# Causal and band masks: a minimum on VectorE's probabilities instead of identity matmuls on the scores

### What is the reference?

```python
# A: dilated sliding window, (window, dilation) = (128,1), (512,4), (2048,16); n = 128 keys
s = einsum('brhnqd,brhnkd->brhnqk', qb, kk)      # a block of queries against its own and the previous block
band = (j >= i) & (j <= i + n)
s = where(band & ~first, s, -1e30)
p = softmax(s); o = p @ v                         # three groups merged by their denominators
# B: block-sparse attention, blocks of 256: the top 3 past blocks and the own block, causal
mask = okc[..., None] & (kpos <= pos)
p = softmax(where(mask, s, -1e30)); o = p @ v
# M: attention into 256 memory tokens, no mask
# then y = sum_i sigmoid(gate_i) * (o_i @ P_i); x += y @ w_out; x += relu(norm(x) @ w_up)^2 @ w_down
```

### What does the change do?

Scores are no longer masked. After the exponential, VectorE takes the minimum of the bf16 probabilities and a table that holds 3e38 where a key is allowed and 0 where it isn't. It works in place, on the first 128 columns of a diagonal tile of branch B and on the whole tile in branch A. The values wait for it. The step for tile i - 1 stands behind the scores of tile i in the common list, and LOOK goes from 2 to 3.

```diff
--- before.py
+++ after.py
@@ -22,10 +22,11 @@
 O3 = 2560
 DIL = (1, 4, 16)
 NEG = -30000.0
+KEEP = 3e38
 EPS = 1e-6
 NSLOT = 3
 NPT = 8
-LOOK = 2
+LOOK = 3
 SWAP = [m + 8 if m < 8 else m - 8 if m < 16 else m for m in range(32)]
 
 
@@ -78,7 +79,7 @@
     ik = np.arange(128)[:, None]
     qq = np.arange(256)[None, :]
     okA = np.where(qq < 128, ik <= qq, ik >= qq - 128)
-    pair = np.where(okA, 0.0, NEG).astype(np.float32)
+    pair = np.where(okA, KEEP, 0.0).astype(np.float32)
     cb = np.concatenate([ident, ones, pair, pair], axis=1).astype(bf)
     inv = (1.0 / (np.float32(500000.0) ** (np.arange(0, 16, 2, dtype=np.float32) / np.float32(16)))).astype(np.float32)
     ang = (np.arange(S, dtype=np.float32)[None, :] * inv[:, None]).astype(np.float32)
@@ -526,6 +527,9 @@
                 bank_left[b] = (("exp", t["score"]["id"]),)
                 t["pi"] = pi
                 cum += t["n"]
+            if 0 < i <= len(tiles) and (tiles[i - 1]["br"] == "A" or tiles[i - 1].get("diag")):
+                t = tiles[i - 1]
+                t["cut"] = add("cut", t=t, pT=t["pi"], of=t["score"]["id"])["id"]
             for t, pv in ends:
                 o = t["o"]
                 if t["br"] == "A":
@@ -838,7 +842,7 @@
 
 PE_SEMS = ("stat", "mk", "mv", "qk", "v", "score", "pv", "route", "bt", "qm", "gate", "mixp", "wo", "up", "down", "turn")
 ACT_SEMS = ("warm", "sqr", "ln", "rstd", "mk0", "mvt", "vt", "exp", "aln", "aexp", "qa", "qm0", "sig", "relu", "ocp")
-DVE_SEMS = ( "h", "mk1", "shuf", "cosm", "qk1", "acc", "fin", "afin", "kmr", "kmb", "gsb", "top", "pick", "qm1", "prod", "x", "outmul", "frec")
+DVE_SEMS = ("cut", "h", "mk1", "shuf", "cosm", "qk1", "acc", "fin", "afin", "kmr", "kmb", "gsb", "top", "pick", "qm1", "prod", "x", "outmul", "frec")
 POOL_SEMS = ("eps", "ropefill", "own0", "own", "ones0", "kmb0", "vmones", "bt0", "vones", "sinm", "qk0", "y1", "y", "u")
 DMA_SEMS = ("w0v", "cb", "gcol", "memload", "rope", "kmz", "stored", "aug_set0", "aug_set1", "aug_mq", "augz1", "augz2")
 
@@ -908,7 +912,6 @@
         ident = cb[:, 0:128]
         ones = cb[:, 128:256]
         pair = cb[:, 256:768]
-        caus = cb[:, 256:384]
         caus4 = cb[:, 256:384].rearrange("p (a t) -> p a t", a=1).to_broadcast([128, 4, 128])
         tmp = {"tmpA": tmpA, "tmpB": tmpB, "tmpC": tmpC}
 
@@ -1016,9 +1019,8 @@
                         w.all_of(s["bfree"])
                         d = t["d"]
                         for j, sub in enumerate(t["subs"]):
-                            e.matmul(bk[:, sub["col"]:sub["col"] + sub["nq"]], lhsT=key[:, sub["st"]:sub["st"] + 127 * d + 1:d],
-                                     rhs=q[:, sub["qp"]:sub["qp"] + sub["nq"]], start=j == 0, stop=False, skip_group_check=True)
-                        m = e.matmul(bk[:, 0:n], lhsT=ident, rhs=caus4 if d == 16 else pair[:, 0:n], start=False, stop=True, skip_group_check=True)
+                            m = e.matmul(bk[:, sub["col"]:sub["col"] + sub["nq"]], lhsT=key[:, sub["st"]:sub["st"] + 127 * d + 1:d],
+                                         rhs=q[:, sub["qp"]:sub["qp"] + sub["nq"]], start=j == 0, stop=j == len(t["subs"]) - 1, skip_group_check=True)
                     elif t["br"] == "B":
                         q, key = sets[t["u"] % 2][0:72, hd, :], sets[t["u"] % 2][0:72, 2 + hd, :]
                         w.wait_ge("qk%d" % hd, (l, t["u"], 0, t["qt"] if t["u"] == 0 else 3))
@@ -1027,8 +1029,6 @@
                             w.wait_ge("qa", (l, t["u"], hd, t["qt"]))
                         w.all_of(s["bfree"])
                         m = e.matmul(bk[:, 0:n], lhsT=key[:, t["kt"] * 128:(t["kt"] + 1) * 128], rhs=q[:, t["q0"]:t["q0"] + n], start=True, stop=True)
-                        if t["diag"]:
-                            m = e.matmul(bk[:, 0:128], lhsT=ident, rhs=caus, start=False, stop=True, skip_group_check=True)
                     else:
                         hm = t["hm"]
                         w.wait_ge("kmz", 0)
@@ -1046,6 +1046,8 @@
                     if t["ofirst"]:
                         w.all_of(o["bfree"])
                     w.wait_ge("exp", t["score"]["id"])
+                    if "cut" in t:
+                        w.wait_ge("cut", t["cut"])
                     p = pT[t["pi"]]
                     if t["br"] == "A":
                         v = vts[t["u"] % 2]
@@ -1208,7 +1210,16 @@
             accn = None
             for s in steps:
                 k, i = s["kind"], s["id"]
-                if k == "hmul":
+                if k == "cut":
+                    t = s["t"]
+                    n = t["n"] if t["br"] == "A" else 128
+                    p = pT[s["pT"]][:, 0:n]
+                    w.wait_ge("exp", s["of"])
+                    o, keep = p, pair[:, 0:n]
+                    if t["br"] == "A" and t["d"] == 16:
+                        o, keep = p.rearrange("p (a t) -> p a t", a=4), caus4
+                    e.tensor_tensor(out=o, in0=o, in1=keep, op=ALU.min).then_inc(sem["cut"], C.up("cut", i))
+                elif k == "hmul":
                     n, c, tt = s["n"], s["c"], s["tt"]
                     w.wait_ge("gcol", 0)
                     w.wait_ge("rstd", s["r"])
```

### What does the profiler show before the change?

How to read it: one execution, slowest core, us unless ns; L and a number is a source line. 1 busy time by engine, 2 the same in 40 slices (tenths; PEclk the granted TensorE clock), 3 DMA queues, 4 the chain that set the end, 5 groups by cost and what they waited for, 6 DMA issues and landing times.

```text
span 2130.6 us, 38291 instructions; the slowest of 8 cores (2120.8 to 2130.6 us)
## 1 busy us (share of the span) xinstructions
PE 2031.0 (95%) x12692; PEld 1028.2 (48%) x12692; DVE 1053.2 (49%) x1744; ACT 823.8 (39%) x1488; POOL 760.6 (36%) x683
## 2 busy tenths in 40 slices
PE   5889999999999999999979999999999999999997
PEld 2456665444444444444445666644444444444443
DVE  5745585334444444333586646743443533444437
ACT  4477855424223111111336786552242311111124
POOL 3514462423423333333244435434242333333330
PEclk9999999999999999999999999999999999999998
DMA  8110015634431222222232112264444122222214
GB/s 224 31 32 17 18 20 156 133 63 85 78 75 31 40 40 40 40 40 40 95 100 36 26 18 35 70 183 78 75 75 73 33 36 38 40 40 40 40 21 158
DMA packets 21788, 133.90 MB, mean 63 GB/s; under 512 B 2504, under 2 KB 4680, under 8 KB 14352
## 3 DMA queue, kind: packets, MB, share of 16 engines
q0 software_dynamic: 12816, 85.99, 22.6%
q1 hardware_dynamic: 8784, 45.47, 6.2%
HBM read 200.65 MB, written 16.78 MB: 102 GB/s over the span
## 4 chain that ended last, share of the span: by engine, by line
PE 83%; DVE 8%; issue 5%; ACT 2%; DMA 1%; POOL 1%; DVEq 0%; SPq 0%; ACTq 0%; POOLq 0%
PE ps L1121 20%; PE ps L1130 19%; PE ps L1092 15%; PE ps L1112 5%; PE ps L961 4%; PE ps L1103 4%; PE ps L1029 4%; PE ps L986 4%; PE ps L1070 2%; DVE hT L1217 1%; PE ps L936 1%; PE ps L972 1%; DVE tmpA L1233 1%; DVE xT_sb L1244 1%; DVE xT_sb L1327 1%
## 5 line engine op out<-in xcount | busy, mean ns | idle before, releaser
L1327 DVE TENSOR_TENSOR xT_sb<-ps,xT_sb 128x512 f32<-128x512 f32 (+1 forms) x584 | 397.9, 683 | 522.7 <-PE ps L1130 393.1
L1393 POOL TENSOR_TENSOR oT<-oT 128x512 bf16<-128x512 bf16 x256 | 270.9, 1059 | 630.1 <-ACT oT L1204 630.0
L1130 PE MATMUL ps<-oT,wr 128*128 128x512 bf16 (+1 forms) x2080 | 462.5, 377 | 13.1 <-DVE xT_sb L1327 13.1
L1121 PE MATMUL ps<-hT,wr 128*128 128x512 bf16 x2048 | 455.1, 379 | 1.3 <-DVE hT L1217 1.3
L1204 ACT ACTIVATE oT<-ps 128x512 bf16<-128x512 f32 x256 | 153.0, 598 | 660.3 <-PE ps L1121 654.4
L1185 ACT ACTIVATE xT_sb<-ps 128x512 bf16<-128x512 f32 (+1 forms) x624 | 326.8, 547 | 185.7 <-PE ps L1021 46.7
L1092 PE MATMUL ps<-hT,wr 128*128 128x512 bf16 x1536 | 363.1, 379 | 0.5 <-ACT xT_sb L1165 0.4
L1130 PEld LDWEIGHTS ps<-oT,wr 128*128 128x128 bf16 x2080 | 202.3, 98 | 258.7 <-issue 26.6
L1121 PEld LDWEIGHTS ps<-hT,wr 128*128 128x128 bf16 x2048 | 200.3, 98 | 242.0 <-issue 2.4
L961 PE MATMUL ps<-hT,wr 128*128 128x512 bf16 x768 | 220.8, 394 | 17.3 <-DVE hT L1217 9.6
L1092 PEld LDWEIGHTS ps<-hT,wr 128*128 128x128 bf16 x1536 | 149.7, 98 | 180.4 <-issue 2.9
(11 more groups left out here) (110 smaller groups left out, 1997.3 us busy)
## 6 DMA issues: line engine op xcount, KB each, us to landing
wr<-wstream POOLq DMA_DIRECT2D x42, 1024.0 KB, 8.6
wr<-wstream POOLq DMA_DIRECT2D x32, 960.0 KB, 8.1
wr<-wstream POOLq DMA_DIRECT2D x11, 768.0 KB, 7.1
xT_sb<-xT SPq DMA_DIRECT2D x16, 512.0 KB, 18.4
xT_sb<-xT SPq DMA_DIRECT2D x4, 2048.0 KB, 13.0
xspill<-xT_sb SPq DMA_DIRECT2D x4, 2048.0 KB, 7.2
xT_sb<-xspill SPq DMA_DIRECT2D x4, 2048.0 KB, 12.5
outT<-xT_sb SPq DMA_DIRECT2D x12, 512.0 KB, 2.6
```

The source lines that it names most:

```text
L1121: m = e.matmul(banks[s["bank"]][:, :], lhsT=wU[:, kc, s["j"] * 128:(s["j"] + 1) * 128], rhs=hT[:, kc, s["tt"] * 512:(s["tt"] + 1) * 512], ...
L1130: m = e.matmul(banks[s["bank"]][:, 0:s["n"]], lhsT=wD[:, jj, s["co"] * 128:(s["co"] + 1) * 128], rhs=uT[s["ui"]][:, jj, s["off"]:s["off"] ...
L1327: e.tensor_tensor(out=dst, in0=banks[s["bank"]][:, 0:n], in1=dst, op=ALU.add).then_inc(sem["x"], C.up("x", i))
L1393: e.tensor_tensor(out=uT[s["ui"]][:, s["j"], :], in0=r, in1=r, op=ALU.mult).then_inc(sem["u"], C.up("u", i))
```

### What were the times without the change?

| | |
|---|---|
| time, median of 3 runs | 2130.1 us |
| profiled execution, its own time | 2132.11 us |
| its span, slowest core (all: 2120.8 to 2130.6) | 2130.6 us |
| TensorE busy | 2031.0 us, 95% |
| VectorE busy | 1053.2 us, 49% |
| ScalarE busy | 823.8 us, 39% |
| GpSimd busy | 760.6 us, 36% |
| granted TensorE clock, mean of the cores | 0.986 to 0.992 |
| 128x512 fp32 sum with a PSUM operand on VectorE (L1327) | 683 ns each |
| 128x512 normalization step on VectorE (L1217, its largest form) | 906 ns each |
| waits of TensorE for ScalarE's exponentials (L1070 <- L1185) | 6.9 us, 15 times |

### Faster or slower?

Slower: a run takes 4.1% more time than it did.

The kernel after takes 2219.44 us (median of 4 runs, 2215.86 to 2221.19) against 2129.82 us for the kernel before, measured beside it: ratio 1.0413, 95% interval 1.0401 to 1.0426. It is slower by 4.1%, where 1% faster was forecast.

What follows compares the result with a forecast made beforehand. TensorE was taken to bound the kernel, busy 2031 of 2130.6 us. Removed matmuls gain 28 us, less 4 us of lost gain and 3 us of new delay at layer starts: 21 us, giving 2109 us, range 2097 to 2125.

Steps and rivals of the forecast that it cites:

- Removing 192 narrow and 80 wide matmuls gives 28 us, nearly all on the chain: Attention masks on TensorE: 192 matmuls holding 0.06 us and 80 holding 0.206 us, removed for a gain of 28 us.
- Values three tiles behind cost nothing, or win back up to 7 us of waits: Attention: the longer distance from scores to values was charged nothing and could recover about 7 us of waits for exponentials.
- The minima take 0.2 and 0.5 us or less, at most 78 us on an engine busy 49%: Masks on VectorE: 192 minima at 0.2 us and 80 at 0.5 us, estimated from fp32 additions, at most 78 us.
- 49% busy means room: VectorE: its busy share of 49% was set against at most 78 us of added minima.
- In the body of attention three tiles of distance hide a minimum; only the start of each layer pays, 7 us: Attention: about a tile more time covers one minimum; at layer starts, 4 us of gain lost and 3 us of delay.
- The strongest way to the other side was 2156 us, values held back behind VectorE's queue: Attention: minima queued behind waiting normalization or rotation steps hold back values, giving 2156 us; no separate chance given.
- 54 us of held-back values: Term of the 2156 us case: TensorE loses 0.2 us at each of 272 tiles, 54 us.

### Why was the prediction wrong?

**Main cause.** The change put 272 minima on VectorE, and they meet GpSimd. A minimum reads two operands from SBUF; when it starts while GpSimd computes the rotation, it ends only after GpSimd's instruction. That befell 68 of them: they took 1.04 us on average and ended 0.08 to 0.29 us behind GpSimd, and the other 204 took 0.27 us on average. The minima held VectorE for 119.9 us, against 70.8 us with GpSimd's rotation lightened, so 49 us was such lengthening. With the rotation lightened in both kernels the change cost 18 us instead of 88. The damage took two routes. In branch B the values waited for late minima. In branch A VectorE filled up: with minima that nobody waited for, each layer's stretch of branch A still took 116 us against 98.8 without any, and in a 60 us window there VectorE rose from 83% busy without masks to 91%. The Trainium skill, SBUF — State Buffer, section Who interferes with whom, says that a VectorE instruction with two SBUF inputs contends with a GpSimd instruction that reads SBUF; the trace agrees, with 1.18 us for a minimum under GpSimd's sum and 0.21 us for one beside none.

**The steps.**

- *Removing 192 narrow and 80 wide matmuls gives 28 us, nearly all on the chain.* Over-sized. Leaving every mask out at the same distance took the kernel from 2137.0 to 2125.4 us, 12 us. The forecast sum took the chain as all TensorE; in attention it also waits for VectorE's rotation and for output buffers, and with fewer matmuls those waits grew.
- *Values three tiles behind cost nothing, or win back up to 7 us of waits.* They cost: the longer distance alone, with the masks still on TensorE, took the kernel to 2137.0 us, 7 us more.
- *The minima take 0.2 and 0.5 us or less, at most 78 us on an engine busy 49%.* This is the step that failed first. They took 0.37 and 0.68 us on average, 119.9 us in all; without GpSimd's rotation beside them 0.22 and 0.40 us, within the estimate. The estimate was scaled from two sums that each read one operand from PSUM (285 and 683 ns; the second is a mean over two widths, and the 512-column ones took 691). Such a sum isn't stretched by GpSimd: of the 584 behind the 683 ns, the 114 that start under a GpSimd sum or product take 693 ns at most, like the rest. The profile before had a warning that was not read: VectorE's rotation sum of two fp32 tiles in SBUF took 685 ns at best and 1244 ns in the median.
- *49% busy means room.* It was the mean over the span. In branch A's stretches of the kernel before, VectorE is busy for 72 of 102 us. With the minima unused and tied to nothing, the kernel still took 2175.4 us, 50 us over the one without masks, two thirds of it in those stretches (98.8 to 116 us each).
- *In the body of attention three tiles of distance hide a minimum; only the start of each layer pays, 7 us.* It did not hide: 61 waits of TensorE for minima, 69.6 us, of which 19 us fell in the first 60 to 70 us of attention in each layer and 50 us in the body. Taking the values' wait away returned 43 us (2219.4 to 2176.1). One tile more of distance returned 5 us, because most of what it gave branch B it took from branch A.
- *The strongest way to the other side was 2156 us, values held back behind VectorE's queue.* The direction was named, but its size stayed within 2%, and a loss of more than 2% got a chance of 0.05. Its own term, 54 us of held-back values, is near the 43 us measured, which is partly luck: it was priced as 0.2 us at each of 272 tiles, and the waits were 61 of 1.1 us. It lacked VectorE's occupied time, 50 us, and it counted the matmuls at 28 us where they gave 12.

A ladder of medians sums it up. Longer distance +7, matmuls gone -12, VectorE's occupied time +50, its standing before the exponentials +1, values waiting for the minima +43: together the measured +90 us between the medians. The terms of the ladder are differences of runs and good to some us each. TensorE's clock is inside the steps and was not measured apart: its mean fell from about 0.99 to 0.974, and in the 60 us window in branch A it was 1.00 where TensorE was busy for 52.4 us and 0.94 where it was busy for 46.0.

### What carries over to other kernels?

Before work is moved from TensorE to VectorE, read VectorE's load in the window where the work lands and not its mean share (here 71% against 49%), and look at what GpSimd does in that window. If the moved instruction reads two operands from SBUF beside a busy GpSimd, cost it by the slow instances of a like instruction (minimum, median and maximum of its line) and not by its clean duration. A mask as a matmul that holds TensorE for 0.06 us can be cheaper than a 0.2 us instruction that has to take its place in VectorE's order before the values may start.

### What did the runs show of the hardware?

- VectorE's minimum of two bf16 tiles in SBUF took 221, 352 and 421 ns for 128, 384 and 512 columns with GpSimd's rotation lightened, that is 0.52 ns per further column. The fp32 sum with a PSUM operand took 421 and 691 ns for 256 and 512 columns, 1.05 ns per further column. The Trainium skill, VectorE: DVE Perf Modes, section The perf-mode tier table, gives `tensor_tensor` on bf16 in SBUF its doubled rate; the trace agrees.
- A VectorE sum with one operand in PSUM was not held up by GpSimd. In the kernel before, the fp32 sums that add a projection's output to the activations took at most 693 ns, the 114 that start under a GpSimd sum or product as well as the 470 others. The rotation sum with both operands in SBUF took 1245 ns in the median over the 83 that start under GpSimd, and 686 ns over the 13 others.
- GpSimd's memset did not hold VectorE up. In the kernel after with the lightened rotation, 14 of VectorE's two-operand rotation sums start under a memset and take 683 to 689 ns. (Sixteen of the 96 take 1.02 to 1.12 us, eight of them beside a memset and eight without one.) Another one, which the memset joins 0.01 us after its start, keeps that duration too:

```profile
173.90 0.69 DVE L1255 TENSOR_TENSOR set<-tmpA,tmpB 64x512 bf16<-64x512 f32 x1
173.91 0.52 POOL L1387 MEMSET set<- 64x512 bf16 x1 [0.40 <-DVE tmpA L1244]
```

- That agrees with what the Trainium skill, SBUF — State Buffer, section Who interferes with whom, states: a GpSimd instruction which only writes does not contend.
- GpSimd is held up in turn. Its rotation sum over tiles of one size took 1254 ns at best and 2196 at worst after the change (1256 and 2282 before it). The 85 of 96 that start while VectorE is in an instruction with two SBUF operands took 1528 ns in the median, the 11 others 1263.
